# Spreading conv pairs and z jobs over the last two slots of a tile, squares moved to ScalarE, and the first exponent of a group made one slot earlier

## The diff under test

The jobs of a tile that are ahead are dealt anew to the third and fourth slot: in the third z 0, conv 0/1 and then z 1 (before: z 0, conv 0/1 and then conv 2/3), in the fourth conv 2/3, conv 4 and then z 2 (before: conv 4, z 1 and then z 2). In the last tile of a group the sample's conv goes from part 2 to part 3 of slot 14, and its z from slot 14 to the front of slot 15; ScalarE now loads the SiLU table at slot 14 as in the other slots of that phase. The squares of the group norm are made by ScalarE (Square) at slots 6, 10, 14, 1 and 2, ahead of its jobs, and no longer by GpSimd at slots 5, 9, 13, 0 and 1. The masked difference and the exponent of a group's first slot (s = 0) are made at the very end of the slot in front, and not at the front of the group's first slot.

```diff
@@ -538,7 +538,7 @@
         if K >= NK_:
             return [], []
         if s == 0:
-            return [K], [K + 1]
+            return ([K], [K + 1]) if K == 0 else ([K + 1], [])
         if s == 1:
             return [], [K + 1]
         return [([K], [K + 1]), ([K + 1], [K + 2]), ([], []), ([], [])][(s - 1) % 4]
@@ -575,17 +575,15 @@
         if K_ < NK_ and 1 <= s_ <= 12:
             r_, c_, z_ = prep_jobs(g_, t_ + 2)
             ph = (s_ - 1) % 4
-            add_jobs((K_, 1), *((r_[0:2], r_[3:5], [z_[0], c_[0], c_[1]], [c_[4], z_[1]])[ph]))
-            add_jobs((K_, 2), *((r_[2:3], [], c_[2:4], [z_[2]])[ph]))
+            add_jobs((K_, 1), *((r_[0:2], r_[3:5], [z_[0], c_[0], c_[1]], c_[2:5])[ph]))
+            add_jobs((K_, 2), *((r_[2:3], [], [z_[1]], [z_[2]])[ph]))
         elif g_ < 3 and s_ >= 13:
             r_, c_, z_ = prep_jobs(g_ + 1, 1)
             sa, sb_, sc = ("raws", g_ + 1, 0, 0), ("convs", g_ + 1, 0, 0), ("zs", g_ + 1, 0, 0)
-            add_jobs((K_, 1), *(([sa] + r_[0:2], r_[3:5], [z_[0], c_[0], c_[1]], [c_[4], z_[1]])[s_ - 13]))
-            add_jobs((K_, 2), *((r_[2:3], [], c_[2:4], [z_[2]])[s_ - 13]))
+            add_jobs((K_, 1), *(([sa] + r_[0:2], r_[3:5], [sc, z_[0], c_[0], c_[1]], c_[2:5])[s_ - 13]))
+            add_jobs((K_, 2), *((r_[2:3], [], [z_[1]], [z_[2]])[s_ - 13]))
         if s_ in (6, 10, 14) and K_ < NK_:
             add_jobs((K_, 2), ("ssq", g_, (s_ - 2) // 4, 5 * g_ + (s_ - 6) // 4))
-        if s_ == 14 and g_ < 3:
-            add_jobs((K_, 2), ("convs", g_ + 1, 0, 0), ("zs", g_ + 1, 0, 0))
         if g_ and s_ == 1:
             add_jobs((K_, 2), ("ssq", g_ - 1, 4, 5 * (g_ - 1) + 3))
         if g_ and s_ == 2:
@@ -600,6 +598,8 @@
             add_jobs((K_, 3), *[("glu", 0, n_ // 4, n_ % 4) for n_ in range(n0_, n1_)])
         if K_ < NK_ and s_:
             add_jobs((K_, 3), ("smp", g_, 0, 16 * g_ + s_ - 1))
+        if s_ == 14 and g_ < 3:
+            add_jobs((K_, 3), ("convs", g_ + 1, 0, 0))
     jobs_at = {}
     job_no = {}
     for i_, j_ in enumerate(jobs):
@@ -1024,12 +1024,6 @@
             if K < NK_:
                 htmp_pool(K)
             s5_hist_pool(K)
-            if s in (5, 9, 13) and K < NK_:
-                sq_pool(5 * g + (s - 5) // 4)
-            if g and s == 0:
-                sq_pool(5 * (g - 1) + 3)
-            if g and s == 1:
-                sq_pool(5 * (g - 1) + 4)
 
     def hst_pool(B):
         g, b = B // 16, B % 16
@@ -1077,24 +1071,6 @@
     def norm_of(n):
         g, i = n // 5, n % 5
         return g, (i + 1) % 5
-
-    def sq_pool(n):
...
-        pool.tensor_tensor(out=sqs[:, :, 0:N], in0=o_, in1=o_, op=ALU.mult).then_inc(sem("sqd"), 1)
-
 
     def job_pe(i, kind, g, tt, m):
         if kind == "conv" and m in (1, 3) or kind == "sy" and tt == 1:
@@ -1285,6 +1261,8 @@
             if K <= NK_:
                 run_jobs_pe((K, 2))
                 run_jobs_pe((K, 3))
+            if K % 17 == 16 and K < 3 * 17:
+                diff_pe(K + 1)
 
 
     def job_act(i, kind, g, tt, m):
@@ -1399,6 +1377,23 @@
             if j[1] not in ("smp", "sbu", "sy"):
                 job_act(*j)
 
+    def sq_act(n):
+        g, tt = norm_of(n)
+        N = 64 if tt == 0 else 512
+        if tt:
+            act.wait_ge(sem("yv"), 17 * g + 4 * tt + 1)
+        else:
+            act.wait_ge(sem("tail"), g + 1)
+        if n:
+            pg, pt = norm_of(n - 1)
+            wait_full(act, "ssq", pg, pt, n - 1)
+        if n == 0:
+            act.wait_ge(sem("dst"), 240)
+        elif n % 5 == 0:
+            act.wait_ge(sem("scl"), n)
+        o_ = om[4][:, 3 * g:3 * g + 3, :] if tt == 0 else oms[tt - 1]
+        act.activation(out=sqs[:, :, 0:N], in_=o_, func=AF.Square).then_inc(sem("sqd"), 1)
+
     def touch(K, n, func):
         k = 2 * (K // 2 % 4) + n
         act.activation(out=tcol[:, k:k + 1], in_=epsc, func=func)
@@ -1406,7 +1401,7 @@
     def table_act(K):
         s = K % 17
         ahead = [func for k, part, func in ((K, 1, AF.Exp), (K + 1, 0, AF.Silu)) if any(gelu_at(i) == (k, part) for i in range(16))]
-        if s and (s - 1) % 4 == 1 and s != 14:
+        if s and (s - 1) % 4 == 1:
             touch(K, 0, AF.Gelu_apprx_tanh if ahead else AF.Silu)
         if s and (s - 1) % 4 == 3:
             touch(K, 0, AF.Gelu_apprx_tanh if ahead else AF.Exp)
@@ -1423,8 +1418,13 @@
             gelu_act(K, 0)
             for k in d1:
                 exp_act(k)
-            run_jobs_act(js[:1])
-            run_jobs_act(js[1:])
+            if s in (6, 10, 14) and K < NK_:
+                sq_act(5 * g + (s - 6) // 4)
+            if g and s == 1:
+                sq_act(5 * (g - 1) + 3)
+            if g and s == 2:
+                sq_act(5 * (g - 1) + 4)
+            run_jobs_act(js)
             for k in d2:
                 exp_act(k)
             if 1 <= K <= NK_:
@@ -1437,6 +1437,8 @@
             if K < NK_ and (s or K == 0) and 16 * g + s < 64:
                 hsb_act(16 * g + s)
             gelu_act(K, 1)
+            if s == 16 and g < 3:
+                exp_act(K + 1)
 
 
     def tev_dve(K):
@@ -1633,7 +1635,9 @@
                 fin_first_dve()
             s5_rem_dve(K)
             for j in jobs_at.get((K, 3), []):
-                if j[1] == "smp":
+                if j[1] == "convs":
+                    continue
+                elif j[1] == "smp":
                     smp_dve(j[0], j[2], j[4])
                 elif j[1] == "glu":
                     glu_dve(j[0], j[3], j[4])
```

## What the kernel has to compute

```python
def mixer(h, ...):
    proj = (h @ w_in).astype(f32)
    u, z, xbc, dt_raw = jnp.split(proj, [...], axis=-1)
    y5, s5_re1, s5_im1 = s5_scan(u, ...)
    v = jax.nn.gelu(y5)
    o5 = v * jax.nn.sigmoid(v @ s5_w_glu + s5_b_glu)
    conv = ssd_conv_b + sum(conv_w[k] * xbc_full[:, k:k + l] for k in range(SSD_CONV))
    xbc_c = jax.nn.silu(conv)
    xs, bm, cm = jnp.split(xbc_c, [...], axis=-1)
    dt = jax.nn.softplus(dt_raw + ssd_dt_bias)
    ys, ssd1 = ssd_chunked(xs, dt, a, bm, cm, ssd0)     # decay = exp(masked difference of cumulated dt*a)
    ys = (ys + ssd_d[:, None] * xh).reshape(b, l, SSD_WIDTH) * jax.nn.silu(z)
    yg = ys.reshape(b, l, SSD_GROUPS, SSD_WIDTH // SSD_GROUPS)
    yg = yg * lax.rsqrt(jnp.mean(yg * yg, axis=-1, keepdims=True) + EPS)
    o_ssd = yg.reshape(b, l, SSD_WIDTH) * ssd_norm
    return jnp.concatenate([o5, o_ssd], axis=-1) @ w_out, ...

def reference(...):
    x = x + 0.5 * swiglu(rmsnorm(x), ...)
    x = x + mixer(rmsnorm(x), ...)
    x = x + 0.5 * swiglu(rmsnorm(x), ...)
    return rmsnorm(x), ...
```

## The kernel as it stood

| | us |
|---|---|
| device times of three runs | 1815.4, 2039.33, 2073.37 |
| their median | 2039.33 |
| the profiled execution | 1809.81 |
| span of its slowest core (core 6) | 1808.8 |
| spans of the eight cores | 1790.9 to 1808.8 |
| its TensorE busy | 1650.7 |
| its VectorE, ScalarE, GpSimd busy | 914.3, 653.4, 557.8 |

### Profiler output for the unedited kernel

One profiled execution on the slowest core, in us unless ns is written; L12 is line 12 of the kernel. 1 busy time (PEld: TensorE's weight loads), 2 busy tenths in 40 slices (PEclk: granted clock), 3 DMA queues, 4 the chain that ended last, 5 costly groups with the idle time before them and its releaser, 6 DMA issues.

```text
span 1808.8 us, 33066 instructions; the slowest of 8 cores (1790.9 to 1808.8 us)
## 1 busy us (share of the span) xinstructions
PE 1650.7 (91%) x10564; PEld 844.1 (47%) x10641; DVE 914.3 (51%) x1788; ACT 653.4 (36%) x1154; POOL 557.8 (31%) x810
## 2 busy tenths in 40 slices
PE   5999999999998798789788889779999999999997
PEld 1454464464554344334333434334455546446445
DVE  3562333235553387687787776733354333233445
ACT  3521011113345466466566667602121111101343
POOL 1677110018847354444554454310010100100000
PEclk9999999999999899889899989889999999999999
DMA  8911615021254854635464477475060600600112
GB/s 190 189 38 41 111 17 89 1 38 43 59 146 146 138 130 116 135 100 131 96 141 106 115 136 170 83 250 114 1 105 1 105 1 1 105 1 1 43 43 108
DMA packets 129954, 162.24 MB, mean 90 GB/s; under 512 B 22172, under 2 KB 99964, under 8 KB 127980
## 3 DMA queue, kind: packets, MB, share of 16 engines
q1 hardware_dynamic: 105484, 104.44, 21.9%
q0 software_dynamic: 24304, 55.67, 17.8%
HBM read 160.70 MB, written 48.83 MB: 116 GB/s over the span
## 4 chain that ended last, share of the span: by engine, by line
PE 74%; DVE 8%; issue 7%; ACT 5%; DMA 4%; SPq 1%; DVEq 0%; POOL 0%; ACTq 0%; POOLq 0%
PE ps L405 17%; PE ps L439 16%; PE ps L432 16%; PE ps L1115 8%; PE ps L1680 6%; DMA x<-xT 2%; PE ps L334 2%; PE ps L1893 1%; PE ps L1140 1%; DVE h L342 1%; ACT x L1321 1%; DVE arena L1610 1%; PE ps L1133 1%; DMA x<-ssd 1%; ACT L1404 1%
## 5 line engine op out<-in xcount | busy, mean ns | idle before, releaser
L495 DVE TENSOR_TENSOR arena<-ps,arena 128x464 bf16<-128x464 f32 (+1 forms) x220 | 131.2, 597 | 460.5 <-PE ps L439 384.1
L432 PE MATMUL ps<-h,arena 128*128 128x464 bf16 (+1 forms) x1760 | 354.4, 343 | 10.3 <-DVE h L342 7.6
L439 PE MATMUL ps<-h,arena 128*128 128x464 bf16 (+1 forms) x1760 | 351.6, 343 | 0.0
L463 ACT ACTIVATE arena<-ps 128x464 f32<-128x464 f32 (+1 forms) x220 | 114.7, 522 | 641.9 <-PE ps L432 627.5
L405 PE MATMUL ps<-arena 128*128 128x464 bf16 (+1 forms) x1760 | 322.4, 342 | 3.6 <-DVE arena L495 2.2
L1115 PE MATMUL ps<-h,arena 128*128 128x512 bf16 (+1 forms) x1237 | 255.8, 358 | 12.3 <-DVE arena L1563 2.6
L479 DVE SCALAR_TENSOR_TENSOR x<-ps,x 128x464 f32<-128x464 f32 (+1 forms) x320 | 190.7, 597 | 117.9 <-PE ps L405 110.4
L432 PEld LDWEIGHTS ps<-h,arena 128*128 128x128 bf16 x1760 | 172.2, 98 | 158.3 <-issue 18.1
L405 PEld LDWEIGHTS ps<-arena 128*128 128x128 bf16 x1760 | 171.3, 98 | 147.8 <-issue 7.3
L439 PEld LDWEIGHTS ps<-h,arena 128*128 128x128 bf16 x1760 | 172.4, 98 | 142.4 <-issue 1.6
L1115 PEld LDWEIGHTS ps<-h,arena 128*128 128x128 bf16 x1280 | 109.8, 102 | 131.6 <-issue 38.4
(11 more groups left out here) (274 smaller groups left out, 1997.3 us busy)
## 6 DMA issues: line engine op xcount, KB each, us to landing
x<-esc SPq DMA_DIRECT2D x32, 384.0 KB, 7.3
x<-ssd SPq DMA_DIRECT2D x64, 192.0 KB, 5.2
ssds<-x SPq DMA_DIRECT2D x64, 192.0 KB, 3.9
arena<-ffn_wg POOLq DMA_DIRECT2D x22, 512.0 KB, 11.9
arena<-ffn_wu POOLq DMA_DIRECT2D x22, 512.0 KB, 14.2
arena<-ffn_wd POOLq DMA_DIRECT2D x22, 512.0 KB, 23.0
arena<-w_ssd POOLq DMA_DIRECT2D x8, 1024.0 KB, 15.9
x<-x_scr SPq DMA_DIRECT2D x8, 1024.0 KB, 16.7
```

The lines of the kernel that those rows point to most:

```text
L432: mm = pe.matmul(pg[:, :w], wg_s(b, fc)[:, kc * 128:(kc + 1) * 128], h[:, kc, t0:t0 + w], start=(kc == 0), stop=(kc == 7))
L439: mm = pe.matmul(pu[:, :w], wu_s(b, fc)[:, kc * 128:(kc + 1) * 128], h[:, kc, t0:t0 + w], start=(kc == 0), stop=(kc == 7))
L463: act.activation(out=sg[n % 2][:, :w], in_=ps[n % 2][:, :w], func=AF.Silu).then_inc(sem("sgd"), 1)
L495: dve.tensor_tensor(out=actb[T % 2][:, fc, :w], in0=ps[2 + n % 2][:, :w], in1=sg[n % 2][:, :w], op=ALU.mult).then_inc(sem("prod"), 1)
```

## Expected

The prediction took TensorE, busiest but not full (83 of 100 us), to bound the 560 us SSD stage. Discounted wins of 15 us less 5 us for ScalarE's squares, plus some clock, gave 1809.8 to about 1798 us, range 1778 to 1816.

## Timing with the edit

Change in run time: -1.0%.

| | before | changed |
|---|---|---|
| undisturbed times, us | 1815.4, 1815.54 | 1792.72 to 1800.47 (4 runs) |
| the profiled execution, us | 1809.81 | 1795.56 |
| median of the die's cores in it, us | 1799.5 and 1800.0 | 1787.7 and 1788.2 |
| TensorE busy, us | 1650.7 | 1644.3 |
| VectorE, ScalarE, GpSimd busy, us | 914.3, 653.4, 557.8 | 896.1, 673.3, 511.2 |

The ratio of the times is 0.9898, with a 95% interval from 0.9858 to 0.9938: 1.02% faster, 18.5 us of 1815. The median of the changed kernel is 1797.32 us.

The account below looks back on a forecast made before the run.

Parts of the forecast that it names:

- Only idle time can be won, and the clock adds a little: SSD stage: TensorE's work stays the same, about 17 us in 100 idle is winnable; less idle may raise the clock somewhat.
- Conv 2/3 in the next slot, 10 us: Conv matmuls and S5 jobs wait 15.1 and 6.3 us for SiLU read-outs; half should go, 10 us.
- The squares, 6.4 us of waits won and 5 us paid on ScalarE: Sum of squares: its 6.4 us wait for GpSimd goes; 16 large squares cost ScalarE 22 us, 5 reaching TensorE.
- GpSimd's relief is off the path: SSD stage: GpSimd's relief of 44.6 us gains nothing, as TensorE's waits name GpSimd only for the squares.
- The exponents, 7 us won: Group starts: difference matmuls wait 12.2 us for an exponent; changing three of four starts should give 7 us.
- A third of the wins, 8 us, given back to VectorE: SSD stage: removed waits partly return behind VectorE, nearly as busy as TensorE; a third of 23 us is taken off.

## Afterwards

### Why the time came close, and which steps failed

The change made the kernel 1.02% faster (ratio 0.9898, interval 0.9858 to 0.9938), 18.5 us of 1815. The main cause is the new dealing of the conv and z jobs: alone it gave 0.9897 (0.9878 to 0.9916), 18.7 us, the whole of the gain. More than half of what it saved in the stage came from TensorE's clock and not from waits, as is shown below. The squares on ScalarE alone gave 6.9 us (0.9962), and moving the exponents alone took 7.6 us away (1.0042).

Two steps of the forecast failed. The exponents were to win 7 us and cost 7.6, the wrong sign. And the forecast held that only idle time can be won, with the clock worth some 2 us on top, where the clock brought most of the gain.

That the time came close, 1798 us against a median of 1797.3, is luck in two ways. The forecast took 11.8 us off the profiled execution of before, 1809.8 us, which is 5.7 us faster than the times of 1815.4 and 1815.5 that the ratio rests on. And its gain of 11.8 us against 18.5 is a sum of misses that partly cancel.

**Only idle time can be won, and the clock adds a little: half missed.** The forecast said that TensorE's work stays and that its idle time, 17 us in 100, is what can be won. The work did stay: between the first and the last chunk's state matmul each kernel runs the same 3892 matmuls. Its idle time fell by 4.5 us, and its busy time by 11.2. The table has means of the six cores of each kernel whose records are complete, one profiled execution each, worked out from the records.

| kernel | stage, us | TensorE busy | TensorE idle | at the lower clock |
|---|---|---|---|---|
| before | 560.7 | 469.4 | 91.3 | 97.2 |
| conv 2/3 and z 1 moved alone | 551.7 | 465.2 | 86.5 | 82.2 |
| whole dealing of conv and z alone | 548.0 | 461.6 | 86.4 | 72.4 |
| squares on ScalarE alone | 558.3 | 475.0 | 83.3 | 110.0 |
| exponents alone | 571.9 | 472.8 | 99.1 | 109.9 |
| whole change | 545.0 | 458.2 | 86.8 | 70.3 |

The last column is the time of the stage in which the granted clock stood at the lower of its two levels, 1.2 instead of 2.4 GHz. So the dealing won 4.9 us of idle time and 7.8 us of busy time: the same matmuls, done faster. One core's rows show it: core 3 in the kernel before, with the dealing alone, with the squares alone on ScalarE, and in the changed kernel (first to last chunk; the first value behind the comma is TensorE's busy time, the third from the end the clock):

```profile
612.42:1170.77 558.35, 468.16 (x3897) 214.80 (x3893) 431.10 (x950) 346.86 (x617) 271.23 (x321) 0.92 0.58 124
```

```profile
613.99:1163.26 549.27, 460.07 (x3897) 211.68 (x3893) 433.07 (x950) 346.98 (x621) 271.11 (x321) 0.94 0.60 126
```

```profile
616.87:1179.57 562.70, 474.55 (x3896) 215.93 (x3893) 406.99 (x951) 366.17 (x635) 227.14 (x303) 0.90 0.58 124
```

```profile
615.91:1161.95 546.04, 461.88 (x3897) 212.42 (x3893) 408.76 (x952) 365.72 (x639) 227.09 (x303) 0.93 0.58 127
```

It isn't chance of one execution: over the whole kernel the mean granted clock was 0.963 before (19 executions), 0.970 with the dealing alone (6), 0.967 with conv 2/3 and z 1 alone (5), 0.960 with the squares alone (8), 0.960 with the exponents alone (9) and 0.971 with the whole change (4). The Trainium skill, in "TensorE: Matmul & The Clock Gate", section "Loop structure matters more than you think", states that the loop nest decides whether matmuls stay at the high clock, and shows a long wait between matmuls as what makes them run at the low one. This case's trace agrees in part: behind a wait of 2.15 us the clock was 0.67 over 5 us, and behind one of 1.46 us in the same place, with the dealing alone, it was 1.00. But the squares took idle time away and lowered the clock all the same; why is open.

**Conv 2/3 in the next slot, 10 us: right in size, half right in mechanism.** Conv 2/3 and z 1 moved alone gave 0.9937 (0.9920 to 0.9955), 11.4 us. The waits of 15.1 and 6.3 us for conv read-outs vanished from these places, but new ones came elsewhere (9.5 us for a z alone), and TensorE's idle time in the stage fell by 4.8 us only. The clock gave back 4.2 us more.

**The sample's conv and z: the overlooked term, about 7 us.** The forecast gave this move no price. The whole dealing is 7.3 us faster than conv 2/3 and z 1 moved alone (3 to 12 us by the intervals). Before, the two jobs stood together in slot 14 behind a sum of squares; in the first group ScalarE needed a table load of 1.28 us and five SiLU of 1.14 us before a bank came free; TensorE waited 2.15 us, the clock was at 0.67 in the 5 us behind that, and 16 conv matmuls took 1.92 us in place of 1.06. With the jobs apart, the wait is 1.46 us and the matmuls take 1.06. In the third group the move does harm: the sample's z now stands behind four table loads, and TensorE waits 4.5 us for it on every core. Around these slots 2 us are won in the sum of three groups; TensorE's idle time in the stage doesn't change (86.5 and 86.4 us), and its busy time falls by 3.6 us as the clock stands higher. Where the rest of the 7.3 us comes from is open.

**The squares, 6.4 us of waits won and 5 us paid on ScalarE: the win was right, the payment came another way.** Moved alone they gave 6.9 us timed (4.2 to 9.8 by the interval), against the 1.4 forecast. A square on ScalarE takes 1.48 us, as estimated (1.4), and took 2.75 on GpSimd (the 2477 ns that the forecast used is a mean with the samples' small squares in it). TensorE's idle time in the stage fell by 8.0 us, 6 of them its waits for squares. Inside the groups it fell too, from 72.2 to 69.7 us, so read-outs held up behind the squares are not what was paid. What was paid is clock: TensorE was busy 5.6 us longer with the same matmuls, as 110 us of the stage lay at the lower clock in place of 97. That the intervals inside the groups grew by 5.3 us, near the 5 charged, is luck. The stage became 2.8 us shorter, less than the 6.9 timed on the slowest core; averaged over cores and executions the kernel took 4.0 us less (1804.9 to 1800.9).

**GpSimd's relief is off the path: held, to within a few us.** Five times VectorE's multiply took 3.10 us in place of 0.55, when it began behind a square on GpSimd, 12.7 us in all, and moving the squares ended that. It is tempting to book these 12.7 us as the gain. With each square on GpSimd cut in three the longest multiply took 1.39 us, and the time was unchanged (0.9994, 0.9976 to 1.0011), though TensorE's wait for squares grew by some 3 us there and could hide a small gain. With the squares on ScalarE, the 8.0 us of idle time won less the 6 for squares leave some 2 us for it.

**The exponents, 7 us won: the wrong sign, and the largest miss.** The forecast took the move at its word: a group's first exponent made a slot earlier. But the end of one slot and the front of the next are the same place in each engine's order: on ScalarE nothing moved at all, and on TensorE the only thing that did was the masked difference of the group's second slot, which now stands ahead of the late matmuls (those that make y and the state of the chunk in front). It needs the first exponent, and ScalarE makes that behind two table loads of 1.28 us. So the wait grew (at the first two group starts it is 4.7 and 6.0 us in the changed kernel, and 3.3 and 3.4 us with the exponents put back as before) and the late matmuls now stand behind it. Alone this part cost 7.6 us, where 7 were to be gained: a miss of some 15 us in one term. Putting it back in the changed kernel gave 0.9875 (0.9851 to 0.9900), 4 us less than with the change, which the intervals don't quite separate.

**A third of the wins, 8 us, given back to VectorE: not seen as such.** Waits did come back, but the timed parts need no such discount: -11.4 us (conv 2/3 and z 1), -7.3 (the sample's jobs), -6.9 (squares) and +7.6 (exponents), -18.0 in all. Against these the forecast was off by 14.6 us too fast on the exponents, and too slow by 7.3 on the sample's jobs, 5.5 on the squares, 1.4 on conv 2/3 and 8 by this discount.

That the parts sum to 18.0 us, near the 18.5 of the whole, doesn't show that they act independently: the intervals leave room for some 9 us either way. The table says that they don't. The idle times add up (-4.9, -8.0 and +7.8 us make -5.1, against -4.5 for the whole), the busy times don't (-7.8, +5.6 and +3.4 make +1.2, against -11.2). The clock that the squares and the exponents each cost alone isn't lost when the dealing stands beside them; why is open.

### What to carry to other kernels

When a diff moves an instruction from the front of one loop body to the end of the body in front, write out each engine's order before pricing it: it may move nothing, and what moves with it may put independent work behind a wait. Price a wait of TensorE by the matmuls behind it too, as they can run at the lower clock: compare its busy time for the same matmuls, and not only its waits, before and after. And parts that each change the clock can't be added up from runs of each alone. A slow instruction in the trace, even 12 us of them, is a gain only if someone waits for it; halve it alone before it is booked.

### What the runs showed of the hardware

- VectorE and GpSimd get in each other's way. A VectorE multiply of two SBUF inputs (128x768, bf16) that starts 0.4 us after a GpSimd square of 128x1536 takes 3.10 us, and 0.55 us else. With GpSimd's work in pieces of 512 columns it takes at most 1.39 us. The rows of before on core 6:

```profile
714.66 3.06 POOL L1096 TENSOR_TENSOR arena<-arena 128x1536 bf16<-128x1536 bf16 x1
```

```profile
715.04 3.10 DVE L1479 TENSOR_TENSOR x<-x 128x768 bf16<-128x768 bf16 x1
```

  Both end at nearly the same time (717.72 and 718.14). The Trainium skill, "SBUF — State Buffer", section "Who interferes with whom", states that only the port pair these two engines share makes them contend, as an exclusive lock, and that a VectorE instruction with two SBUF inputs contends with a GpSimd instruction that reads SBUF; the trace agrees, with 3.10 us in place of 0.55.
- Order decides who suffers. The last product of a group's sample tail took 3.57 us when it began 0.35 us behind a GpSimd product of 3.71 us (before, core 6), and 0.80 us when it began 0.55 us ahead of it (changed kernel, core 7, first group; in its second and third group it began 0.35 us and more behind and took 3.57 us again).
- A square of 1536 columns took 2.75 us on GpSimd and 1.48 us on ScalarE, 1.9 times as fast, for the same bf16 data in SBUF.
- The same 3892 matmuls of the stage kept TensorE busy for 469.4 us with 97 us of it at the lower clock, and for 458.2 us with 70 us there (means of six cores, before and changed).
